# Finer bookkeeping of SBUF ranges and a new order of loads, squares and norms in a decoder layer

## The edit

The scheduler's cells of a strided access now cover only the parts touched, not the whole stretch between the first and the last. X is loaded by quarters of the tokens, not by quarters of the chunks. In the per-head norm of the attention output (subln), the four squares move to the end of the head's attention and use four buffers. Head 0's query projection runs t=0 and then t=1. In cross-attention the norm of X moves behind the key and value projections of the memory.

```diff
@@ Sched._cells
-        lo = ap.offset * dsz
-        ext = 1
-        for st, n in list(ap.ap)[1:]:
-            ext += (n - 1) * abs(st)
-        hi = lo + ext * dsz
+        dims = [(st, n) for st, n in list(ap.ap)[1:] if n > 1]
         nm = ap.tensor.name
-        return [(nm, c) for c in range(lo // self.G, (hi - 1) // self.G + 1)]
+        run = 1
+        while dims and dims[-1][0] == run:
+            run *= dims[-1][1]
+            dims.pop()
+        outer = 1
+        for _, n in dims:
+            outer *= n
+        starts = [ap.offset]
+        if outer <= 256:
+            for st, n in dims:
+                starts = [b + i * st for b in starts for i in range(n)]
+            ext = run
...
+        cells = set()
+        for b in starts:
+            lo = b * dsz
+            hi = lo + ext * dsz
+            cells.update(range(lo // self.G, (hi - 1) // self.G + 1))
+        return [(nm, c) for c in sorted(cells)]
@@ build
-        def load_x(src_d, cw):
-            toks = []
+        def load_x(src_d):
             for q in range(4):
-                toks.append(S.op('sp', lambda e, q=q: e.dma_start(out=X[:, 4 * q:4 * q + 4, :],
-                                                                    in_=src_d[4 * q:4 * q + 4].rearrange("c p t -> p c t")),
-                                 [cw[4 * q + 3]] if cw else [], dma_sem=f'ldx{q}', wr=[X[:, 4 * q:4 * q + 4, :]]))
-            return [toks[c // 4] for c in range(16)]
-
-        tx = load_x(xp_d, None)
-        th = rmsnorm(X, 16, 2, T, P_FFN1, H, 1e-6, D, [t_setup], cwaits=tx)
+                qs = slice(q * 256, (q + 1) * 256)
+                S.op('sp', lambda e, qs=qs: e.dma_start(out=X[:, :, qs], in_=src_d[:, :, qs].rearrange("c p t -> p c t")),
+                     [], dma_sem=f'ldx{q}', wr=[X[:, :, qs]])
+
+        load_x(xp_d)
+        th = rmsnorm(X, 16, 2, T, P_FFN1, H, 1e-6, D, [t_setup])
         tx1 = ffn(1, th)
         barrier()
-        ct = [None] * 16
-        thp = rmsnorm(X, 16, 2, T, P_MIX, HP, 1e-6, D, [tx1], ctoks=ct)
-        tx = load_x(xo_d, ct)
-        barrier()
-        th = rmsnorm(X, 16, 2, T, P_FFN1, H, 1e-6, D, [], cwaits=tx)
+        thp = rmsnorm(X, 16, 2, T, P_MIX, HP, 1e-6, D, [tx1])
+        load_x(xo_d)
+        th = rmsnorm(X, 16, 2, T, P_FFN1, H, 1e-6, D, [])
@@ head_proj_q
-                for kc in range(16):
-                    for t in range(2):
+                order = [(kc, t) for t in range(2) for kc in range(16)] if hd == 0 else [(kc, t) for kc in range(16) for t in range(2)]
+                for kc, t in order:
@@
-        def head_subln(hd, od_tok):
+        def head_subln_sq(od_tok):
+            toks = {}
+            for t in range(2):
+                for dvc in range(2):
+                    k = 2 * t + dvc
+                    toks[(t, dvc)] = S.op('act', act_fn(SQ[k], OD[:, dvc, tsl(t)], AF.Square), [od_tok, sq_rd[k]], sig=True)
+            return toks
+
+        def head_subln(hd, sqt):
             for t in range(2):
                 bank = 4 if t == 0 else 7
                 for dvc in range(2):
-                    k = dvc
-                    tsq = S.op('act', act_fn(SQ[k], OD[:, dvc, tsl(t)], AF.Square), [od_tok, sq_rd[k]], sig=True)
-                    sq_rd[k] = MM(bank, PS[bank], ONES, SQ[k], dvc == 0, dvc == 1, [tsq], sig=True)
+                    k = 2 * t + dvc
+                    sq_rd[k] = MM(bank, PS[bank], ONES, SQ[k], dvc == 0, dvc == 1, [sqt[(t, dvc)]], sig=True)
@@
-        od_tok = None
+        sqt = None
         for hd in range(8):
             head_proj_q(hd)
             if hd > 0:
-                head_subln(hd - 1, od_tok)
+                head_subln(hd - 1, sqt)
             qr = head_proj_kv(hd)
             od_tok = head_attn(hd, qr)
-        head_subln(7, od_tok)
+            sqt = head_subln_sq(od_tok)
+        head_subln(7, sqt)
@@ cross-attention
-        th = rmsnorm(X, 16, 2, T, P_XA, H, 1e-6, D, [xt])
         tmh = rmsnorm(MT, 16, 1, 256, P_MEM, MH, 1e-6, D, [t_mem])
-        barrier()
         for hd in range(4):
             bi, blk, ltok = fetch(('xk', hd))
...
             release(bi, tk_)
+        th = rmsnorm(X, 16, 2, T, P_XA, H, 1e-6, D, [xt])
         for hd in range(4):
             bi, blk, ltok = fetch(('xq', hd))
```

More of the change, by code:

```diff
@@ L76, in _cells @@
     def _cells(self, ap):
-        if str(ap.space) == 'DRAM' or 'DRAM' in str(ap.space):
+        if 'DRAM' in str(ap.space):
             return ()
         dsz = mybir.dt.size(ap.dtype)
-        lo = ap.offset * dsz
-        ext = 1
-        for st, n in list(ap.ap)[1:]:
-            ext += (n - 1) * abs(st)
-        hi = lo + ext * dsz
-        nm = ap.tensor.name
-        return [(nm, c) for c in range(lo // self.G, (hi - 1) // self.G + 1)]
+        dims = [(st, n) for st, n in list(ap.ap)[1:] if n > 1]
+        nm = ap.tensor.name
+        run = 1
[10 more added lines that the diff above has]
+            ext = run
+        else:
+            ext = run
+            for st, n in dims:
+                ext += (n - 1) * abs(st)
+        cells = set()
[4 more added lines that the diff above has]
+        return [(nm, c) for c in sorted(cells)]
     def op(self, eng, fn, waits=(), sig=False, dma_sem=None, rd=(), wr=()):
@@ L456, in head_proj_q @@
                 tk_ = [None, None]
-                for kc in range(16):
-                    for t in range(2):
-                        tk_[t] = MM(banks[t], PS[banks[t]], bv[:, kc, comp * 128:(comp + 1) * 128], H[:, kc, tsl(t)],
-                                    kc == 0, kc == 15, [ltok] if kc == 0 else [])
+                order = [(kc, t) for t in range(2) for kc in range(16)] if hd == 0 else [(kc, t) for kc in range(16) for t in range(2)]
+                for kc, t in order:
+                    tk_[t] = MM(banks[t], PS[banks[t]], bv[:, kc, comp * 128:(comp + 1) * 128], H[:, kc, tsl(t)],
+                                kc == 0, kc == 15, [ltok] if kc == 0 else [])
                 if comp == 1:
```

## The computation

```python
D_MODEL = 2048; BATCH = 4; SEQ = 2048; MEM_LEN = 256; DIFF_HEADS = 8; D_FF = 5504
def layer(x, mem):                     # x [4, 2048, 2048], mem [4, 256, 2048], float32
    x = x + 0.5 * swiglu(rms_norm(x, ffn1_norm), ffn1_w_gate, ffn1_w_up, ffn1_w_down)
    h = rms_norm(x, mix_norm)
    q, k, v, gate_b, gate_c, u, ga_pre, gc_pre = split(h @ w_mix_in)
    ya = diff_attention(q, k, v, lam)                  # causal, 8 heads of 2 x 128, v of 256
    ya = (rms_norm(ya, diff_subln, 1e-5) * (1 - lam_init)) @ w_attn_out   # norm per head
    yc = (gate_b * causal_depthwise_conv(gate_c * u, conv_w)) @ w_conv_out
    x = x + (sigmoid(ga_pre + b0) * ya + sigmoid(gc_pre + b1) * yc) @ w_mix_out
    x = x + cross_attention(rms_norm(x, xattn_norm), rms_norm(mem, mem_norm), w_xq, w_xkv, w_xo)
    x = x + 0.5 * swiglu(rms_norm(x, ffn2_norm), ffn2_w_gate, ffn2_w_up, ffn2_w_down)
    return rms_norm(x, final_norm)
```

## The kernel as it stood

| what | value |
|---|---|
| time, median of 3 runs | 5145.61 us (5144.77 to 5146.19) |
| the profiled execution | 5147.85 us |
| its span on the slowest core (core 1) | 5146.2 us |
| spans of the eight cores | 5131.7 to 5146.2 us |
| PE busy | 4755.1 us, 92% |
| DVE busy | 1220.4 us, 24% |
| ACT busy | 769.4 us, 15% |
| PE in the chain that ended last | 89% |
| mean granted PE clock, core 1 | 0.963 |
| PE waits for ACT's L279 | 194.9 us in 53 waits |
| PE waits for DVE's L293 | 58.9 us in 8 waits |
| PE waits for ACT's L276 | 33.8 us in 9 waits |

### Its profile

How to read it: one execution, slowest core, us unless ns; L and a number is a source line. 1 busy time by engine, 2 the same in 40 slices (tenths; PEclk the granted TensorE clock), 3 DMA queues, 4 the chain that set the end, 5 groups by cost and what they waited for, 6 DMA issues and landing times.

```text
span 5146.2 us, 63116 instructions; the slowest of 8 cores (5131.7 to 5146.2 us)
## 1 busy us (share of the span) xinstructions
PE 4755.1 (92%) x24736; PEld 2379.3 (46%) x24736; DVE 1220.4 (24%) x1711; ACT 769.4 (15%) x1686; POOL 256.8 (5%) x490
## 2 busy tenths in 40 slices
PE   4999999779999996999999999999999689999995
PEld 1444444334444442666666664444444234444442
DVE  2111111421120213233333333221112541111213
ACT  2000000120000001333333330000001120000001
POOL 0000000000000000000000000000000000000000
PEclk9999999889999998999999999999999689999997
DMA  5353534433534435111111104455557323534533
GB/s 118 57 95 57 95 60 81 79 95 58 95 66 77 82 59 128 25 27 26 26 26 26 17 14 74 74 75 78 77 76 151 66 49 57 95 60 87 82 55 94
DMA packets 82943, 352.12 MB, mean 68 GB/s; under 512 B 8032, under 2 KB 10208, under 8 KB 62560
## 3 DMA queue, kind: packets, MB, share of 16 engines
q0 software_dynamic: 69984, 303.69, 36.3%
q1 hardware_dynamic: 12672, 44.40, 2.7%
HBM read 634.94 MB, written 16.78 MB: 127 GB/s over the span
## 4 chain that ended last, share of the span: by engine, by line
PE 89%; DVE 5%; DMA 2%; issue 2%; ACT 1%; another core or an unknown queue 0%; ACTq 0%; DVEq 0%; SPq 0%; POOLq 0%
PE ps L262 86%; PE ps L260 4%; DVE arena L293 3%; ACT arena L279 1%; DVE arena L296 1%; DMA arena<-x_prev 1%; DMA xspill<-arena 1%; DMA arena<-x_own 0%; DVE arena L290 0%; DMA arena<-wbig 0%; DVE arena L285 0%; ACT arena L276 0%; DVE arena L282 0%; ACTq L759 0%
## 5 line engine op out<-in xcount | busy, mean ns | idle before, releaser
L262 PE MATMUL ps<-arena 128*128 128x512 bf16 (+3 forms) x23072 | 4706.5, 359 | 331.1 <-ACT arena L279 194.9
L262 PEld LDWEIGHTS ps<-arena 128*128 128x128 bf16 x23072 | 2228.0, 98 | 2685.9 <-issue 509.5
L285 DVE TENSOR_TENSOR arena<-ps,arena 128x512 bf16<-128x512 f32 (+2 forms) x602 | 355.1, 616 | 2310.3 <-PE ps L262 2062.7
L279 ACT ACTIVATE arena<-ps 128x256 bf16<-128x256 f32 (+2 forms) x1106 | 452.4, 430 | 2420.1 <-PE ps L262 2383.8
L315 POOL DMA_DIRECT2D arena<-wbig x485 | 255.9, 528 | 4802.6 <-PE ps L262 4730.6
L293 DVE SCALAR_TENSOR_TENSOR arena<-ps,arena 128x512 f32<-128x512 f32 x384 | 247.4, 686 | 662.0 <-PE ps L262 662.0
L260 PE MATMUL ps<-arena 128*128 128x256 bf16 (+1 forms) x1664 | 316.2, 273 | 12.6 <-ACT arena L279 12.6
L279 ACT ACTIVATE arena<-arena 128x512 bf16<-128x512 f32 (+4 forms) x304 | 159.7, 603 | 563.4 <-DVE arena L293 233.3
L293 DVE SCALAR_TENSOR_TENSOR arena<-arena 128x512 bf16<-128x512 f32 (+3 forms) x304 | 219.8, 789 | 6.8 <-DVE arena L296 0.5
L276 ACT ACTIVATE arena<-ps 128x512 bf16<-128x512 f32 (+2 forms) x184 | 81.7, 481 | 907.0 <-PE ps L262 857.3
L296 DVE RECIPROCAL arena<-ps 128x256 f32<-128x256 f32 (+1 forms) x72 | 139.3, 1935 | 321.4 <-PE ps L262 321.4
(11 more groups left out here) (6 smaller groups left out, 0.8 us busy)
## 6 DMA issues: line engine op xcount, KB each, us to landing
arena<-wbig POOLq DMA_DIRECT2D x157, 1024.0 KB, 9.4
arena<-wbig POOLq DMA_DIRECT2D x136, 512.0 KB, 6.1
arena<-wbig POOLq DMA_DIRECT2D x144, 352.0 KB, 4.6
arena<-wbig POOLq DMA_DIRECT2D x48, 320.0 KB, 4.4
arena<-x_prev SPq DMA_DIRECT2D x4, 2048.0 KB, 47.2
arena<-x_own SPq DMA_DIRECT2D x4, 2048.0 KB, 16.3
xspill<-arena SPq DMA_DIRECT2D x1, 8192.0 KB, 35.0
arena<-xspill SPq DMA_DIRECT2D x4, 2048.0 KB, 31.2
```

Of the source, the lines that this page charges most:

```text
L262: fn = lambda e, o=out, l=lhsT, r=rhs, s=start, p=stop: e.matmul(o, l, r, start=s, stop=p)
L279: return lambda e, o=out, i=in_, f=func, k=kw: e.activation(out=o, in_=i, func=f, **k)
L285: return lambda e, o=out, x=a, y=b, p=op: e.tensor_tensor(out=o, in0=x, in1=y, op=p)
```

## Forecast, written ahead of the run

The prediction took PE to bound the kernel, with 89% of the chain of waits. Its terms, 38 + 11 + 3 + 8 + 4 - 12 = 52 us less, gave 5094 us, range 5079 to 5113.

## Timing with the edit

Run time went down by 1.3%.

The kernel is faster: the ratio of the times is 0.9869, with a 95% interval of 0.9854 to 0.9884. The median of ten runs is 5085.17 us (5073.43 to 5856.6) beside 5146.44 us for the kernel before. In many runs the cores of one die were granted a lower clock for a while; the medians contain these runs and the ratios do not, and for a kernel that had hardly another run I give the slowest core of the undisturbed die (5144.5 us for the kernel before). The traced execution after took 5075.92 us, and its longest span is 5074.3 us on core 1, against 5146.2 us, also on core 1.

A forecast was written before the change was run, and what follows sets the result against it.

The forecast's parts named there:

- The waits: Between heads, PE's waits of 1.87 and 3.57 us for squares go: 5.4 us at each of seven boundaries, 38 us.
- The clock behind the waits: At head boundaries, 130 matmuls take 29.7 us where 28.1 would do; 1.6 us more gained per boundary, 11 us.
- My row: Profile reading at a head boundary: granted clock 0.92 at the wait and 0.96 behind it.
- The last head: Squares made at the end of the last head's attention save about 3 us.
- The loads of X by token quarters: First load gains perhaps 4 us, second load 8 us, by loading X in token quarters.
- The step that was too long: Second load: half starts at about 1014.5 us and t=0's sums end near 1045, for a gain of 8 us.
- The narrow packets: At the first load of X, packets of 1 KB instead of 4 KB may take back its 4 us gain.
- Head 0's new order: At head 0 it gives nothing: PE waits until 2057 us for ACT, which waits for the 35 us spill.
- Cross-attention: With nothing covering the memory's load, the stage takes 114 us against 102: 12 us lost.
- The strongest way to the slower side: X loads stretch 15 us each, DVE's subln chain delays key projections, cross-attention loses 20: about 5190 us; chance of slower 0.03.

## Looking back

### Why the prediction was right

The forecast was 5094 us in a range of 5079 to 5113, faster by 52 us. The measured median is 5085.17 us, and between the two traced executions the gain is 72 us of span (5146.2 to 5074.3). The direction, the stages and their signs came out; most terms were too small. That the median lies in the range is in part luck: the five quickest of the ten runs took 5073.43 to 5075.51 us, which is below the range, the sixth took 5094.83 us, and the median is the mean of the fifth and the sixth.

**The main cause is the per-head norm of the attention output.** Before, TensorE waited at each of seven head boundaries about 1.9 us for a first pair of squares and 3.6 us for a second pair, which ScalarE reached only behind a square root. Now all four squares are made at the end of the attention. The eight heads take 62.4 us less (1012.0 to 949.6 us), of the 71.9 in all. That part of the change alone, in the kernel before, gave a run of 5081.87 us, and 949.6 us for the heads on core 5 of its other run.

**The waits were sized right.** I expected 38 us, 5.4 at each of seven boundaries. TensorE's wait for ScalarE's squares between head 0's key projection and the convolution fell from 43.3 to 5.4 us, which is 37.9. The 5.4 left is the last head, where there is no query projection to lie under.

**The clock behind the waits was the right mechanism, and its size was too small.** I counted 1.6 us per boundary, 11 us, from the one boundary at head 1, where 130 matmuls took 29.7 us instead of 28.1. Others took up to 31.0 us, as the chain of waits before already listed; over seven boundaries they took 212.2 us. My row, 0.92 over 7 us, was a mean that hid a drop to 0.50, half the clock, at the end of the wait and in the matmuls behind it. With the waits filled by matmuls whose result is overwritten they took 197.7 us, 14.5 less, and the granted clock around the two waits that I compared was 1.00 instead of 0.92 and 0.82. The kernel as a whole then took 5129.12 to 5131.5 us. The Trainium skill, "TensorE: Matmul & The Clock Gate", section "HAM oscillation — how this bites in real kernels", tells of a loop that starts each tile at the lower clock because it waited for data before it. The traces here agree in kind, with 0.70 to 0.92 granted in the 7 us around each of the seven boundaries, though here the waits are for ScalarE and stand between long stretches of matmuls.

**The last head was undersized:** 3 us were expected, and from the start of its value projection to the convolution it took 86.8 us before and 80.8 after. Of these 6.0 us, 4.5 lie behind the attention's last reciprocal (9.8 to 5.3 us).

**What the heads' 62.4 us are made of.** From the start of the query projection to the end of the key projection the seven boundaries took 352.0 us before and 296.6 after, 55.4 less: 37.9 of waiting and 17.5 of matmuls and sums that ran quicker. With the last head's 6.0 that is 61.4; the other 1.0 lies in the attention stretches, which scatter by 1.7 us from head to head in both traces.

**The loads of X by token quarters gave 18 us instead of 12.** The first gave 5.8 (expected 4), the second 12.3 (expected 8). The step that was too long is the way from the start of the second load to the end of t=0's sums: I had 30.5 us (1014.5 to 1045), and it took 25.7 (1007.8 to 1033.5), since the squares could begin 16.6 us after the issue. With the old loads put back alone into the kernel after, that kernel took 5089.1 to 5091.3 us on the slowest core of a die that kept its clock; the first dense run started at 93.8 us again and the stage around the second load took 168.4 us instead of 156.2.

**The narrow packets were a risk that hardly showed.** They are 1 KB instead of 4 KB. The second load's two halves of 4 MB took about 16.6 and 18.0 us (253 and 233 GB/s), against 29.1 us for all 8 MB before, from the first of four issues to the last landing (288 GB/s). The transfers differ in size and issue too, so the share of the packet size is not separated. The Trainium skill, "DMA: Bandwidth & Descriptors", section "Specifications", asks for at least 512 B per transfer for line rate. 1 KB lies above that; no run here changes the packet size alone.

**Head 0's new order gave nothing, as expected.** From the start of the spill of X to the next run of TensorE it is 36.2 us before and 36.5 after; in both the run starts 1.16 us after the spill has landed, since the copies on ScalarE wait for it. No run undid this part alone.

**Cross-attention lost, and slightly less than forecast.** I expected 12 us; the two traces give 10.1. With the norm of X put back in front of the memory's norm, the kernel took 5064.21 and 5067.1 us, some 9 us less than with the whole change, and that stage was back at 216.4 us (216.6 before, 226.7 after). The norm of X had covered the memory's load and lost that use. Behind the value projection nothing covers it either, because its sums queue on TensorE behind that projection.

**The strongest way to the slower side did not happen.** It had VectorE's chain hold two PSUM banks until the key projection waited as long as before. TensorE ran 197 matmuls over the boundary with no wait: the reads of these banks come under the first half of the key projection, which uses other banks. Cross-attention lost 10.1 us and not 20, and both loads of X gained.

**The bookkeeping has its share, though it adds no work by itself.** With the old cells and all else as after, the kernel took 5122.3 to 5123.4 us, read in the same way, 49 us more than with the whole change. A token quarter of X then counts as everything between its ends, so the four loads ran one after the other (36.8 us for the second load) and 15 of 16 squares waited for the last.

### What to carry to other kernels

When a dense engine waits for small work of another at every turn of a loop, look at the program order on the other engine: here four squares stood behind copies and a square root that they did not need, and moving them was worth more than their wait, since the matmuls behind ran at a lower clock. Before moving a norm behind other work, ask what it covers: the one in cross-attention hid a 13 us load, and moving it lost 10 us in a change that gained 72. A load split along a new axis pays only if the dependency tracker sees the split: the same loads were worth 18 us with fine cells and cost 32 us with coarse ones, against the loads as they had been.

### What the runs showed of the hardware that I had not expected

Work that is thrown away made the kernel faster: with 168 matmuls in the waits the eight heads took 16.7 us less. The clock did not answer to the same wait in the same way each time. Around a wait of 1.84 us, with only 0.25 to 0.28 us more behind it, it stayed at 1.00 at six of seven boundaries and was 0.72 over 5 us at the other; with some 1.9 and 3.6 us of waiting a short distance apart it fell at all seven, to between 0.70 and 0.92 over 7 us. In steps of 1 us the lower level shows as 0.50: at the third boundary before it held from about 2437.7 to 2444.1 us, and the matmuls behind the wait ran at it. So a mean of 0.82 over 7 us hid a drop to half. Why the one boundary with the short wait differs from the six the runs do not tell.
